# An eighteenth weight slot, a second staging buffer, a final norm by token halves, and two edits of TensorE's start and idle work

## The diff under test

- hs, a scratch tile of 1 MB, is an eighteenth slot, for the first expert weights of each layer. The squares of norms 1 and 3, which used it, go to xg.
- The staging tile y_sb becomes two, each with its own semaphore of stores.
- The final norm makes its reciprocal roots per half of the tokens. VectorE multiplies the second half by the gain before its root is known. The scaling of the second half's rows by the root is then split between ScalarE and VectorE.
- The first weight block is loaded in two column halves, and TensorE starts on the first when it is there.
- Two matmuls on zeros stand before the first transposes in place of three, and one idle matmul of 512 columns is added behind the one that makes the slot positions, ahead of the token gather.

```diff
@@ load planning
+            last_load[HS_SLOT] = ("raw_b", layer)
+            free_slots.insert(0, HS_SLOT)
             w13(0)
+            free_slots.remove(HS_SLOT)
@@ SyncE
-                load(name, place(name).rearrange("p (a b) -> p a b", a=KD), w[:, :, col:col + 256])
+                dst = place(name).rearrange("p (a b) -> p a b", a=KD)
+                if name == ("z", 0, 0):
+                    sp.dma_start(dst[:, :, 0:P], w[:, :, col:col + P]).then_inc(half_loaded, 16)
+                    load(name, dst[:, :, P:256], w[:, :, col + P:col + 256])
+                else:
+                    load(name, dst, w[:, :, col:col + 256])
@@ ScalarE
-                nc.scalar.activation(hs[:, tile, :], src, ACT.Square, scale=D ** -0.5,
+                squares_to = xg.rearrange("p k s -> p (k s)")[:, tile * D:(tile + 1) * D] if n in (1, 3) else hs[:, tile, :]
+                nc.scalar.activation(squares_to, src, ACT.Square, scale=D ** -0.5,
...
-                    if p == PAIRS - 1:
-                        act.wait_ge(scattered, 8 * layer + (4 if half else 2))
-                    elif half == 0 and Y_PAIRS * layer + p:
-                        act.wait_ge(y_stored, 16 * (Y_PAIRS * layer + p))
-                    nc.scalar.activation(y_sb[:, half * BANK:(half + 1) * BANK], bank_ap(half), ACT.Copy)\
+                    if half == 0 and (layer or p >= 2):
+                        act.wait_ge(y_stored[p % 2], 16 * (Y_PAIRS // 2 * layer + p // 2))
+                    nc.scalar.activation(y_sb[p % 2][:, half * BANK:(half + 1) * BANK], bank_ap(half), ACT.Copy)\
...
             squares(4)
+            act.wait_ge(last_scaled, 1)
+            act.wait_ge(rstd_ready, 2 * NX)
+            nc.scalar.activation(h[:, 1, 0:BANK], last_rows[:, 0:BANK], ACT.Copy, scale=rstd[:, NX - 1, 1:2])\
+                .then_inc(out_readyA, 1)
@@ VectorE
-            for i in range(4):
-                vec.wait_ge(rstd_ready, 2 * (NX - 1) + i // 2 + 1)
-                piece = h[:, i // 2, (i % 2) * BANK:(i % 2 + 1) * BANK]
-                V.scalar_tensor_tensor(out=piece, in0=piece,
-                                       scalar=rstd[:, NX - 1, i // 2:i // 2 + 1],
-                                       in1=final_gain[:, (i % 2) * BANK:(i % 2 + 1) * BANK],
-                                       op0=ALU.mult, op1=ALU.mult).then_inc(out_ready, 1)
+            vec.wait_ge(h_updated, 16)
+            V.tensor_tensor(last_rows, h[:, 1, :], final_gain[:, 0:D], ALU.mult).then_inc(last_scaled, 1)
+            vec.wait_ge(rstd_ready, 2 * NX - 1)
+            for half in range(2):
+                cols_i = slice(half * BANK, (half + 1) * BANK)
+                V.scalar_tensor_tensor(out=h[:, 0, cols_i], in0=h[:, 0, cols_i], scalar=rstd[:, NX - 1, 0:1],
+                                       in1=final_gain[:, cols_i], op0=ALU.mult, op1=ALU.mult).then_inc(out_ready, 1)
+            vec.wait_ge(rstd_ready, 2 * NX)
+            vec.wait_ge(last_scaled, 1)
+            V.tensor_scalar(h[:, 1, BANK:D], last_rows[:, BANK:D], rstd[:, NX - 1, 1:2], None, ALU.mult)\
+                .then_inc(out_ready, 1)
@@ TensorE
-                wait_slot(name)
+                if name == ("z", 0, 0):
+                    pe.wait_ge(half_loaded, 16)
+                else:
+                    wait_slot(name)
...
-            keep_busy(7, zeros[:, 0:P], zeros, 3)
+            keep_busy(7, zeros[:, 0:P], zeros, 2)
...
+                keep_busy(jobs.at[("x", n, 1)]["bank"], ident, const[:, 0:BANK], 1)
```

More of the change, by code:

```diff
@@ L192, in hybrid_kernel @@
         xg = view(KD * SG, (KD, SG))
+        last_rows = xg.rearrange("p k s -> p (k s)")[:, 0:D]
         silu_t = view(HID)
@@ L196, in hybrid_kernel @@
         turned_w = [view(T), head_gain[:, 0:T]]
-        y_sb = view(D)
-        logit_part = y_sb[:, 0:T]
+        y_sb = [view(D) for _ in range(2)]
+        logit_part = y_sb[0][:, 0:T]
         assert top[0] <= ARENA - 2 * SLOT
         spare = [arena[:, 0:SLOT], arena[:, SLOT:2 * SLOT], arena[:, ARENA - 2 * SLOT:ARENA - SLOT],
-                 arena[:, ARENA - SLOT:ARENA], xT.rearrange("p k t -> p (k t)")]
+                 arena[:, ARENA - SLOT:ARENA], xT.rearrange("p k t -> p (k t)"), hs.rearrange("p t d -> p (t d)")]
         slot_ap = [ring[:, i, :] for i in range(NSLOT)] + spare
@@ L246, in hybrid_kernel @@
         diag_ready, row_set, rope_scaled = sem("diag_ready"), sem("row_set"), sem("rope_scaled")
-        z_scaled, gain0_loaded = sem("z_scaled"), sem("gain0_loaded")
+        z_scaled, gain0_loaded, half_loaded = sem("z_scaled"), sem("gain0_loaded"), sem("half_loaded")
         h_updated, h_copiedA = sem("h_updated"), sem("h_copiedA")
@@ L270, in hybrid_kernel @@
         counters_set, zero_stored = sem("counters_set"), sem("zero_stored")
-        y_filled, y_copied, y_stored, y_added = sem("y_filled"), sem("y_copied"), sem("y_stored"), sem("y_added")
+        y_filled, y_copied, y_added = sem("y_filled"), sem("y_copied"), sem("y_added")
+        y_stored = [sem(f"y_stored{i}") for i in range(2)]
         rows_ready, scattered = sem("rows_ready"), sem("scattered")
@@ L283, in hybrid_kernel @@
         more_base = [sem(f"more_base{i}") for i in range(2)]
-        warm_zeroed, router_padded, out_ready, out_stored = sem("warm_zeroed"), sem("router_padded"), sem("out_ready"), sem("out_stored")
+        warm_zeroed, router_padded, out_ready, out_readyA, last_scaled, out_stored = sem("warm_zeroed"), sem("router_padded"), sem("out_ready"), sem("out_readyA"), sem("last_scaled"), sem("out_stored")
         w_in_0 = A["w_in_0"].rearrange("(p k) n -> p k n", k=KD)
@@ L304, in hybrid_kernel @@
         loads, free_slots, last_load, slot_total = {}, list(range(NSLOT)), {}, [0] * len(slot_ap)
-        SPARE = list(range(NSLOT, len(slot_ap)))
+        SPARE, HS_SLOT = list(range(NSLOT, len(slot_ap) - 1)), len(slot_ap) - 1
         def plan_load(name, dmas=1):
@@ L470, in by_tile @@
         def by_tile(n):
-            return n < 4
+            return n < NX
         def wait_h(eng, n, tile):
@@ L660, in _ @@
             for i in range(4):
-                sp.wait_ge(out_ready, i + 1)
+                if i == 2:
+                    sp.wait_ge(out_readyA, 1)
+                else:
+                    sp.wait_ge(out_ready, min(i, 2) + 1)
                 cols_i = slice((i % 2) * BANK, (i % 2 + 1) * BANK)
@@ L784, in collect @@
                         pool.wait_ge(hid_filled, PAIRS * layer + before[2] + 1)
-                pool.wait_ge(y_stored, 16 * Y_PAIRS * (layer + 1))
+                for i in range(2):
+                    pool.wait_ge(y_stored[i], 16 * (Y_PAIRS // 2) * (layer + 1))
                 for t in range(TT):
@@ L1019, in store @@
                     act.wait_ge(y_copied, 2 * (b0 + p) + 2)
-                    nc.scalar.dma_start(y_dram[layer][p * S2:(p + 1) * S2, :], y_sb).then_inc(y_stored, 16)
+                    nc.scalar.dma_start(y_dram[layer][p * S2:(p + 1) * S2, :], y_sb[p % 2]).then_inc(y_stored[p % 2], 16)
                 hidden_done(0)
@@ L1509, in moe @@
                             vec.wait_ge(more_pe[layer], k + 5)
-                            V.tensor_copy(y_sb, bank_ap(0, 2)).then_inc(more_vec[layer], 1)
+                            V.tensor_copy(y_sb[0], bank_ap(0, 2)).then_inc(more_vec[layer], 1)
                     vec.wait_ge(more_done[layer], 1)
@@ L1640, in project @@
                 for c in range(2):
+                    if name == ("z", 0, 0) and c:
+                        wait_slot(name)
                     for k in range(KD):
@@ L1974, in moe, with scatter @@
                 down_half(p, 1)
-                def scatter(i, w, first):
+                def scatter(i, w, y, first):
                     t = (i // 2) * P
                     return nc.tensor.matmul(bank_ap(4 + i), w[:, t:t + P],
-                                            y_sb[:, (i % 2) * BANK:(i % 2 + 1) * BANK],
+                                            y[:, (i % 2) * BANK:(i % 2 + 1) * BANK],
                                             start=first, stop=True, skip_group_check=True)
@@ L1985, in scatter_pair @@
                         pe.wait_ge(y_copied, 2 * (b0 + p) + i % 2 + 1)
-                        scatter(i, turned_w[(p - 1) % 2], p == PAIRS - 2).then_inc(scattered, 1)
+                        scatter(i, turned_w[(p - 1) % 2], y_sb[p % 2], p == PAIRS - 2).then_inc(scattered, 1)
                 hidden_half(p + 1, 0)
@@ L2022, in moe @@
                             for i in range(4):
-                                ins = scatter(i, turned_w[0], False)
+                                ins = scatter(i, turned_w[0], y_sb[0], False)
                             ins.then_inc(more_pe[layer], 1)
```

## The computation

```python
def hier_moe(x, w_g, b_g, w_e, b_e, w1, w3, w2):
    ...
    combine = jnp.einsum('tk,tke->te', w_top, jax.nn.one_hot(eid, MOE_EXPERTS, dtype=jnp.float32))
    out = jnp.zeros((T, D), jnp.float32)
    for e in range(MOE_EXPERTS):
        hdn = jax.nn.silu(xt @ w1[e]) * (xt @ w3[e])
        out = out + combine[:, e:e + 1] * (hdn @ w2[e]).astype(jnp.float32)
...
    for layer in range(DEPTH):
        mixer, params = mixers[layer]
        h = h + mixer(rms_norm(h, mix_norms[layer]), *params)
        h = h + hier_moe(rms_norm(h, ffn_norms[layer]), *moes[layer])
    return rms_norm(h, final_norm)
```

## The kernel as it stood

| | before |
|---|---|
| median of 3 runs | 560.74 us (560.68 to 564.64) |
| profiled execution: its time, its span | 559.18 us, 557.4 us |
| TensorE busy | 538.8 us, 97% of the span |
| VectorE, ScalarE, GpSimd busy | 171.1, 130.9, 67.4 us |
| chain that ended last: TensorE, DMA, VectorE | 89%, 4%, 3% of the span |
| moved by DMA | 158.26 MB, mean 284 GB/s |
| waits of TensorE for others, all | under 10 us |

### Its profile

One profiled execution on the slowest core, in us unless ns is written; L12 is line 12 of the kernel. 1 busy time (PEld: TensorE's weight loads), 2 busy tenths in 40 slices (PEclk: granted clock), 3 DMA queues, 4 the chain that ended last, 5 costly groups with the idle time before them and its releaser, 6 DMA issues.

```text
span 557.4 us, 6911 instructions
## 1 busy us (share of the span) xinstructions
PE 538.8 (97%) x2701; PEld 334.4 (60%) x2701; DVE 171.1 (31%) x457; ACT 130.9 (23%) x311; POOL 67.4 (12%) x116
## 2 busy tenths in 40 slices
PE   8999999999989999999899999999999899999993
PEld 5788888894453434433388788888745543434331
DVE  1352234130165202110523234336202731202016
ACT  3173311340030111121210211266302201121212
POOL 2200023310110000001121010035201100000020
PEclk9999999999989999999999997999999999999998
DMA  6998861972485999999999992295034689999992
GB/s 188 354 348 217 292 259 40 349 284 82 151 302 180 412 413 393 402 414 403 325 349 349 348 383 83 90 373 216 1 113 151 264 285 412 413 412 412 410 382 104
DMA packets 75087, 158.26 MB, mean 284 GB/s; under 512 B 11197, under 2 KB 44717, under 8 KB 74925
## 3 DMA queue, kind: packets, MB, share of 16 engines
q1 hardware_dynamic: 72108, 147.30, 73.3%
q10 hardware_dynamic: 1728, 6.29, 2.8%
q0 software_dynamic: 1216, 4.20, 2.0%
HBM read 150.43 MB, written 7.35 MB: 283 GB/s over the span
## 4 chain that ended last, share of the span: by engine, by line
PE 89%; DMA 4%; DVE 3%; ACT 1%; issue 1%; POOL 1%; SPq 0%; POOLq 0%; DVEq 0%; ACTq 0%
PE psum L460 79%; PE psum L1869 6%; PE psum L464 3%; DMA ring<-y_rows,slot_row 2%; DMA y_rows<-arena 1%; PE psum L1978 1%; DMA ring<-in_w_in_dram 1%; ACT hs L820 1%; POOL ring L789 1%; ACT xT L847 0%; DVE h L1593 0%; DVE h L1517 0%; DVE arena L1393 0%; DVE hs L1480 0%; DVE xT L1136 0%
## 5 line engine op out<-in xcount | busy, mean ns | idle before, releaser
L460 PE MATMUL psum<-ring,arena 128*64 128x512 f32 (+2 forms) x832 | 197.9, 562 | 1.7 <-ACT arena L1002 0.9
L460 PEld LDWEIGHTS psum<-ring,arena 128*64 128x64 f32 (+2 forms) x832 | 70.0, 141 | 109.8 <-issue 105.8
L460 PE MATMUL psum<-xT,ring 128*128 128x256 f32 x512 | 115.1, 385 | 1.6 <-DMA ring<-in_w_in_dram 1.3
L460 PEld LDWEIGHTS psum<-xT,ring 128*128 128x128 f32 x512 | 97.9, 193 | 17.1 <-issue 2.4
L460 PE MATMUL psum<-arena 128*64 128x512 f32 (+5 forms) x404 | 92.8, 430 | 0.0
L460 PEld LDWEIGHTS psum<-arena 128*128 128x128 f32 (+2 forms) x404 | 51.2, 170 | 24.4 <-issue 20.5
L460 PE MATMUL psum<-ring,xT 128*128 128x256 f32 x256 | 56.7, 380 | 0.0
L460 PEld LDWEIGHTS psum<-ring,xT 128*128 128x128 f32 x256 | 48.3, 190 | 6.8 <-issue 0.3
L1421 DVE TENSOR_TENSOR arena<-psum,arena 128x256 f32<-128x256 f32 x16 | 6.8, 425 | 147.0 <-ACT arena L992 147.0
L847 ACT ACTIVATE arena<-psum 128x256 f32<-128x256 f32 (+6 forms) x47 | 20.6, 456 | 97.1 <-PE psum L460 96.9
L1015 ACT ACTIVATE arena<-psum 128x512 f32<-128x512 f32 x32 | 18.9, 598 | 73.5 <-PE psum L460 59.0
(11 more groups left out here) (185 smaller groups left out, 358.2 us busy)
## 6 DMA issues: line engine op xcount, KB each, us to landing
ring<-in_moe_w_dram SPq DMA_DIRECT2D x96, 512.0 KB, 12.4
ring<-in_w_in_dram SPq DMA_DIRECT2D x24, 1024.0 KB, 11.9
ring<-in_moe_w_dram SPq DMA_DIRECT2D x24, 1024.0 KB, 17.5
arena<-in_moe_w_dram SPq DMA_DIRECT2D x28, 512.0 KB, 9.7
ring<-in_w_out_dram SPq DMA_DIRECT2D x8, 1024.0 KB, 12.2
arena<-in_moe_w_dram SPq DMA_DIRECT2D x6, 1024.0 KB, 10.8
y_rows<-arena ACTq DMA_DIRECT2D x12, 512.0 KB, 6.9
ring<-in_nsa_cmp_k_dram SPq DMA_DIRECT2D x4, 1024.0 KB, 11.8
```

What stands on the lines that cost most here:

```text
L460: return nc.tensor.matmul(o, lhsT, rhs, start=first, stop=last)
```

## Expected

TensorE, busy for 97% of the span, was taken as the bound, so only gaps, its slow stretch and the tail could give time: 0.1 + 0.9 + 1.6 + 1.3 = 3.9 us, predicting 556.8 us, range 554.6 to 559.8.

## Measured

The edit saved 0.81% of the run time.

| | before | after |
|---|---|---|
| median, 20 runs each | 560.51 us (555.62 to 564.64) | 555.71 us (552.62 to 559.05) |
| ratio, with its 95% interval | 1 | 0.9919 (0.99 to 0.9937) |
| profiled execution: time, span | 559.18 us, 557.4 us | 557.6 us, 555.7 us |

The change gains 0.81%: 4.5 us of 560.5 (3.5 to 5.6). Gains in us are worked out from such a ratio throughout; it is not the quotient of the two medians, which lie 4.8 us apart here, and where the two disagree by more, both are given. Single executions of one kernel spread over 6 to 9 us, and the two profiled ones are only 1.6 us apart. So one pair of traces can't account for the gain; the parts had to be timed.

The account below looks back on a forecast made before the run.

Parts of the forecast that it names:

- TensorE's start: At the first projection: half the block lets it start about 1.2 us sooner, but the wait moves; 0 to 0.2 us gained.
- The first gather: Layer 0's first token gather: an idle matmul fills most of the gap; 1.6 us if the clock stays, counted as 0.9.
- The end of layer 0: Rows return and h reaches the transposes: one more slot was to gain 1.6 us of at most 2.1.
- the two waits that it names: TensorE's waits at the end of layer 0: 1.2 us for h and 0.8 us for expert weights.
- a shorter backlog of weights: Before layer 0's experts: the slot lets 1 MB, some 2.5 us, move early, so backlog, store and rows end sooner.
- The tail: Last two scalings, by halves, end near 552.8 instead of 554.84; four stores still cost 0.6 us each; 1.3 us gained.
- The second staging buffer: Takes away waits of ScalarE that TensorE didn't feel; 0 us gained.

## Looking back

### Why the total was nearly right and two of its terms were not

The largest single cause of the gain is the idle matmul ahead of the first token gather, which holds TensorE's granted clock at 1.00 there. With it alone the kernel took 558.72 us against 560.32 (2.6 us by the ratio, 1.3 to 3.8; 1.6 us by the medians), and the changed kernel without it took 557.93, which gives back 2.3 of the 4.5 us. Eight profiles were taken, with two first gathers each. In the four kernels without the idle matmul, seven of eight gathers took 5.3 to 5.4 us. In the four with it, all eight took 3.7 us. The forecast was 3.9 us; 4.5 were measured.

The rest shows when the clock is taken out. Executions of one kernel differ mainly by their mean granted clock: the time multiplied by this clock is nearly constant (553.1 us with a standard deviation of 0.6 in 35 executions of the kernel before). So a mean of this product compares kernels as if their clocks were equal:

| kernel | executions | mean clock | mean of time x clock | its standard error |
|---|---|---|---|---|
| before (two chips, the same on both) | 35, 18 | 0.9875 | 553.1 us | 0.1, 0.2 |
| idle matmul alone | 12 | 0.9911 | 553.4 us | 0.4 |
| slot alone | 12 | 0.9850 | 552.0 us | 0.2 |
| final norm alone | 12 | 0.9873 | 552.5 us | 0.3 |
| idle matmul and slot | 12 | 0.9896 | 551.1 us | 0.3 |
| these two and the final norm | 7 | 0.9903 | 550.5 us | 0.2 |
| all but the idle matmul | 12 | 0.9888 | 551.4 us | 0.2 |
| the whole change | 20 | 0.9911 | 550.6 us | 0.1 |

Of the 4.5 us, then, about 2.0 are clock, which the idle matmul alone gives as well, and about 2.5 are work and waits, which it does not give. Of these the slot has 1.1 us alone and 2.2 us beside the idle matmul, and the final norm has 0.6 to 0.7 us. These shares are estimates, worked out from the table, and the 0.0025 of clock that the slot alone lost may be chance.

- **TensorE's start** was forecast at 0 to 0.2 us, because the wait would move to a later load. It did: the first projection starts 1.05 us sooner (8.82 against 9.87), but then TensorE waits 1.2 us for the gate biases, which land at 17.75. SyncE issues them after the whole first block, and that lands at about 10.3 in place of 9.8. At 41 us the changed kernel is 0.26 us behind the profile before (41.27 against 41.01); of the other kernels with the whole block four reach this point at 41.3 to 41.7 us, one at 43.1. The waiting load was named as the second block; it was a smaller one behind it. That the value is about nothing fits, but no run has the halves alone.
- **The first gather** was forecast at 0.9 us: 1.6 us in layer 0, times a little over a half. The mechanism was right and the size was too small. The forecast took the one profile before as typical, in which layer 1's gather was fast (3.74 us). In the three other kernels without the idle matmul, layer 1's gather was as slow as layer 0's, so there were two falls to save, worth 1.6 us each, and no gather behind the idle matmul was slow. With the idle matmul alone the gain was less than these 3.3 us (1.6 to 2.6). The profiles show the clock falling elsewhere then: with the idle matmul alone in the first projection, and with idle matmul and slot at 275 us.
- **The end of layer 0** was forecast at 1.6 us of at most 2.1 for the slot (the two waits that it names add up to 2.0), on the step that a shorter backlog of weights makes the store and the returned rows faster. That step failed in every profile. With the slot alone the kernel took 560.25 us (ratio 1.0004), the store and the indirect loads took 15.8 us against 15.9, and the last row came 111.1 us after the first gather had started, as before. TensorE's wait for weights (0.8 us) went, and its wait for h grew from 1.2 to 2.1 us. In all eight profiles the stretch from the first gather to the transposes of the next norm is 111.8 to 112.4 us, when the gather's 1.6 us is taken off where it was slow.
- **The slot's use elsewhere** was not in the forecast. All five profiled kernels with it wait nothing for expert weights; the three without it wait 0.8, 1.0 and 3.7 us, the last with the idle matmul alone. There the experts of layer 1 took 112.0 us from the first gather to the last addition, and 110.1 with the slot added, as in the profile before. With both edits the kernel took 556.8 us against 559.82, 3.1 us under before. At equal clock the slot is worth 1.1 us alone (552.0 against 553.1) and 2.2 us beside the idle matmul (551.1 against 553.4). Where it gains the 1.1 us the profiles don't show: the one profile of the kernel before waited only 0.8 us for expert weights, and its own time x clock (551.9 us, good to about 1 us) is below the mean of its kind. The usual execution may wait longer; that is not shown.
- **The tail** was forecast at 1.3 us and came to 1.2 in the traces of the changed kernel, where the returned rows come ahead of TensorE. With the final norm alone, in the profiled execution, they came late, and the tail gained 0.1 us: GpSimd's power (the reciprocal root) took 1.54 us beside VectorE's multiplication in place of 0.56. The Trainium skill, SBUF — State Buffer, section "SBUF: two separate sides", calls the ports that VectorE and GpSimd share "an **exclusive lock**, not a bandwidth split", taken also by a VectorE operation with two SBUF inputs against a GpSimd operation that reads SBUF. The trace agrees: the power began at 551.70, 0.1 us into that multiplication, and ended at 553.24, 0.4 us after its end at 552.82. The times don't settle what the final norm is worth: alone 0.6 us (2.1 faster to 0.9 slower), beside the other two edits 1.2 us by the ratios and 0.6 by the medians.
- **The second staging buffer** was forecast at 0, and nothing was seen of it; no run has it alone.

So the sum came out near partly by luck. The 1.6 us of the slot did not come where they were forecast, and the gather was given 0.7 to 1.7 us too little; that the slot gained something at another place made up for part of the rest.

The pair of profiles also understates the gain. Their times differ by 1.6 us, while the medians of 20 runs differ by 4.8. The profile before had only one of the two slow gathers. The profile after had a fall of the clock at 275 us, behind TensorE's 2.3 us wait for h, which stretched the transposes and what follows them until the first projection by 0.8 us (3.56 us against 2.74).

### What to carry to other kernels

Where TensorE is busy for 97% of the span, look for the matmuls that run at half clock behind a short wait. One idle matmul in the gap (1.3 us long here, 0.45 left of it) is cheap to try, and one trace is not enough to size it, since a fall may be absent in the profiled run. Before adding buffer room to end a wait, ask which wait comes next: here the rows returning through HBM ended last in layer 0, and a weight slot could not move them. A part that shows no gain alone may have met a set of executions with a lower clock, so compare time x clock as well as time. An operation put on VectorE beside a short GpSimd operation on the critical chain can take back what it hides (1.1 of 1.2 us here); in the three profiles where GpSimd had started first it paid.

### What the runs showed of the hardware that had not been expected

The granted clock explains most of the spread of one kernel's executions. In 35 runs of the kernel before, the mean clock lies between 0.981 (563.3 and 563.7 us) and 0.994 (556.5 and 556.9 us); time times clock is 553.1 us on average with a standard deviation of 0.6 us. For the changed kernel the means are 0.9911 and 550.6 us over 20 runs. Against these 35 runs, then, 0.36% of the time (0.9911 / 0.9875, 2.0 us) was gained by the clock and 0.46% (550.6 / 553.1, 2.5 us) by less work and waits. With the idle matmul alone the clock gives the same 0.36% and the product stays (553.4 us). The mean clock also counts the tail behind the last matmul, where a fall costs nothing: over the last 8.3 us of the kernel with idle matmul and slot it was 0.64, over the last 7.7 us of the one with all but the idle matmul 0.83. So the product of a single execution can be off by over 1 us, and only means of many are compared here.

The clock also falls where TensorE has no gap. Between 340 and 348 us all but one of the eight profiles show some microseconds at 0.50 (1.2 GHz); TensorE is busy for the whole 8 us in all eight. The one without took 87.29 us for the stretch of 540 matmul records that holds it, the kernel before 90.55 us. The Trainium skill, TensorE: Matmul & The Clock Gate, section "What's actually happening", calls the number of slow matmuls at a kernel's start run-variable. These runs show such variation in the middle of a kernel: behind the same wait of 1.3 us the gather of layer 0 took 5.37 us and that of layer 1 3.74 us in the one profile before. What sets off the fall at 341 us was not tried.

Falls partly move: the three kernels with both the idle matmul and the slot all had one at 275 to 280 us, behind a wait of 2.1 to 2.3 us for h. The two with the slot but with the slow gather of layer 0 waited as long (2.1 us) and had none there.
